# A two-block hybrid network: the MLA query projection regrouped by kind of column, six column blocks in place of eight

### What is the reference?

```python
def mla_attention(c_q, c_kv, k_rope, q_norm_g, w_uq, kv_norm_g, w_ukv, cos, sin):
    b_, l_, _ = c_q.shape
    q = (rms_norm(c_q, q_norm_g) @ w_uq).reshape(b_, l_, MLA_HEADS, QK_NOPE + QK_ROPE)   # 8 x (64 + 32)
    q_nope, q_rope = jnp.split(q, [QK_NOPE], axis=-1)
    q_rope = apply_rope(q_rope, cos[:, None, :], sin[:, None, :])
    ...
    qf = jnp.concatenate([q_nope, q_rope], axis=-1) * ((QK_NOPE + QK_ROPE) ** -0.5)
```

### Which lines change?

The weight w_uq is loaded by four transfers in place of one. In SBUF the 32 rotated columns of all eight heads stand first (256 columns), then the 64 plain columns of all heads (512 columns). TensorE computes six blocks of 128 columns in place of eight of 96: the first bank holds the rotated columns of all heads, banks two and three hold the plain ones. ScalarE copies the first bank with four operations (32 partitions, two heads each) and each of the others with two (64 partitions, two heads each). GpSimd waits for the first bank's copies only.

```diff
-MISC += ["uq%d" % _i for _i in range(4)] + ["kn%d" % _i for _i in range(8)] + ["vt%d" % _i for _i in range(3)]
+MISC += ["uq%d" % _i for _i in range(3)] + ["kn%d" % _i for _i in range(8)] + ["vt%d" % _i for _i in range(3)]
...
-            sp.dma_start(w_uq[:], d["w_uq"][0].rearrange("(c p) n -> p c n", p=P)).then_inc(s["mla_loaded"], 16)
+            for c in range(2):
+                uq = d["w_uq"][0][c * P:c * P + P, :].rearrange("p (h e) -> p h e", h=HEADS)
+                for c0, e0, e1 in ((0, NOPE, QK), (HEADS * ROPE, 0, NOPE)):
+                    sp.dma_start(w_uq[:, c, c0:c0 + HEADS * (e1 - e0)].rearrange("p (h e) -> p h e", h=HEADS),
+                                 uq[:, :, e0:e1]).then_inc(s["mla_loaded"], 16)
...
-            pe.wait_ge(s["mla_loaded"], 32)
+            pe.wait_ge(s["mla_loaded"], 80)
             pe.wait_ge(s["kv_normed"], 1)
-            for j in range(4):
+            for j in range(3):
                 b = open_bank("uq%d" % j)
                 for i in range(2):
                     for c in range(2):
-                        mm = pe.matmul(b[0:QK, i * ROWS:(i + 1) * ROWS], w_uq[:, c, (2 * j + i) * QK:(2 * j + i + 1) * QK],
+                        mm = pe.matmul(b[:, i * ROWS:(i + 1) * ROWS], w_uq[:, c, (2 * j + i) * P:(2 * j + i + 1) * P],
                                        cq_z[:, c, :], start=c == 0, stop=c == 1)
...
-                    for j in range(4):
+                    def two_blocks(j, rows):
+                        return bank("uq%d" % j)[rows, :].rearrange("p (h r) -> p h r", h=2)
+
+                    await_full(act, "uq0")
+                    for i in range(4):
+                        last = nc.scalar.copy(qT[NOPE:QK, i:HEADS:4, :], two_blocks(0, slice(i * ROPE, (i + 1) * ROPE)))
+                    last.then_inc(read_sem("uq0"), 1)
+                    for j in (1, 2):
                         await_full(act, "uq%d" % j)
-                        nc.scalar.copy(qT[0:QK, 2 * j:2 * j + 2, :], bank("uq%d" % j)[0:QK, :]
-                                       .rearrange("p (h r) -> p h r", h=2)).then_inc(read_sem("uq%d" % j), 1)
+                        for i in range(2):
+                            last = nc.scalar.copy(qT[0:NOPE, 4 * j - 4 + i:4 * j:2, :],
+                                                  two_blocks(j, slice(i * NOPE, (i + 1) * NOPE)))
+                        last.then_inc(read_sem("uq%d" % j), 1)
...
             pool.wait_ge(s["sc_ready"], 1)
-            for j in range(4):
-                await_read(pool, "uq%d" % j)
+            await_read(pool, "uq0")
```

### What does the profiler show before the change?

One profiled execution on the slowest core, in us unless ns is written; L12 is line 12 of the kernel. 1 busy time (PEld: TensorE's weight loads), 2 busy tenths in 40 slices (PEclk: granted clock), 3 DMA queues, 4 the chain that ended last, 5 costly groups with the idle time before them and its releaser, 6 DMA issues.

```text
span 883.5 us, 14135 instructions
## 1 busy us (share of the span) xinstructions
PE 871.3 (99%) x5946; PEld 797.2 (90%) x5946; DVE 599.6 (68%) x841; ACT 426.8 (48%) x613; POOL 113.5 (13%) x102
## 2 busy tenths in 40 slices
PE   8999999999999999999999999999999999999996
PEld 7997999998887988879999988889988899999885
DVE  5999995687486584787555554587986765555445
ACT  6645463456653874426444443345553554444320
POOL 0433630122002311011000000021100200000000
PEclk9999999999999999999999999999999999999998
DMA  9863666663254862447565555467543766566531
GB/s 317 243 187 92 192 180 168 181 177 111 96 167 144 257 172 95 142 144 242 188 191 181 180 191 189 144 207 237 174 146 114 240 194 182 181 186 191 190 120 47
DMA packets 116009, 154.18 MB, mean 175 GB/s; under 512 B 5392, under 2 KB 91819, under 8 KB 115915
## 3 DMA queue, kind: packets, MB, share of 16 engines
q1 hardware_dynamic: 114218, 148.31, 54.7%
q0 software_dynamic: 1728, 4.98, 1.8%
HBM read 151.44 MB, written 1.05 MB: 173 GB/s over the span
## 4 chain that ended last, share of the span: by engine, by line
PE 84%; DVE 12%; SPq 2%; DMA 1%; issue 1%; ACT 0%; DVEq 0%
PE acc L586 24%; PE acc L587 23%; PE acc L588 23%; DVE w_lo L1616 4%; DVE conv L1771 3%; PE acc L670 2%; PE acc L673 2%; PE acc L671 2%; DMA staged<-in_w_in 1%; PE misc L754 1%; SPq L466 1%; DVE sc_acc L1791 1%; DVE rope_t L1732 1%; PE misc L993 1%; PE acc L910 1%
## 5 line engine op out<-in xcount | busy, mean ns | idle before, releaser
L1616 DVE TENSOR_TENSOR w_lo<-staged,w_hi 128x1024 fp32r<-128x1024 f32 (+1 forms) x274 | 336.2, 1248 | 153.0 <-ACT w_hi L1198 152.2
L586 PE MATMUL acc<-x_hi,w_hi 128*128 128x256 f32 (+2 forms) x1288 | 366.0, 284 | 0.9 <-DVE m L1854 0.9
L587 PE MATMUL acc<-x_lo,w_hi 128*128 128x256 f32 (+2 forms) x1288 | 363.6, 282 | 0.0
L588 PE MATMUL acc<-x_hi,w_lo 128*128 128x256 f32 (+2 forms) x1288 | 361.1, 280 | 0.0
L1198 ACT CAST w_hi<-staged 128x1024 fp32r<-128x1024 f32 (+1 forms) x274 | 278.4, 1044 | 91.3 <-DMA staged<-in_ffn_w_down 45.9
L586 PEld LDWEIGHTS acc<-x_hi,w_hi 128*128 128x128 f32 x1288 | 241.6, 188 | 3.6 <-issue 1.9
L588 PEld LDWEIGHTS acc<-x_hi,w_lo 128*128 128x128 f32 x1288 | 243.7, 189 | 0.0
L587 PEld LDWEIGHTS acc<-x_lo,w_hi 128*128 128x128 f32 x1288 | 242.1, 188 | 0.7 <-issue 0.2
L586 PE MATMUL acc<-w_hi,h_hi 128*128 128x512 f32 (+1 forms) x176 | 67.0, 381 | 0.0
L587 PE MATMUL acc<-w_lo,h_hi 128*128 128x512 f32 (+1 forms) x176 | 66.9, 380 | 0.0
L588 PE MATMUL acc<-w_hi,h_lo 128*128 128x512 f32 (+1 forms) x176 | 66.9, 380 | 0.0
(11 more groups left out here) (391 smaller groups left out, 1178.2 us busy)
## 6 DMA issues: line engine op xcount, KB each, us to landing
staged<-in_ffn_w_gu SPq DMA_DIRECT2D x88, 512.0 KB, 3.6
staged<-in_w_in SPq DMA_DIRECT2D x58, 512.0 KB, 3.7
staged<-in_ffn_w_down SPq DMA_DIRECT2D x44, 512.0 KB, 3.5
staged<-in_gla_w_in SPq DMA_DIRECT2D x24, 512.0 KB, 3.7
staged<-in_moba_w_in SPq DMA_DIRECT2D x24, 512.0 KB, 3.9
staged<-in_w_o SPq DMA_DIRECT2D x8, 512.0 KB, 3.8
staged<-in_gla_w_out SPq DMA_DIRECT2D x8, 512.0 KB, 3.7
staged<-in_moba_w_out SPq DMA_DIRECT2D x8, 512.0 KB, 3.6
```

Of the source, the lines that this page charges most:

```text
L586: pe.matmul(dst, st_hi, mv_hi, start=start, stop=False)
L587: pe.matmul(dst, st_hi, mv_lo, start=False, stop=False)
L588: return pe.matmul(dst, st_lo, mv_hi, start=False, stop=stop)
L1616: nc.vector.tensor_tensor(lo, raw, hi, ALU.subtract).then_inc(split, 1)
```

### How fast was the old version?

| | before |
|---|---|
| device time, median of 3 runs | 885.58 us (885.23 to 885.6) |
| the profiled execution's own time | 885.2 us |
| its span | 883.5 us |
| TensorE matmul busy | 871.3 us (99%) |
| VectorE busy | 599.6 us (68%) |
| ScalarE busy | 426.8 us (48%) |
| GpSimd busy | 113.5 us (13%) |
| share of the chain that ended last: TensorE, VectorE | 84%, 12% |
| granted TensorE clock, mean | 0.997 |

### Faster or slower?

Slower: a run takes 0.56% more time than it did.

| | before | changed |
|---|---|---|
| median device time | 885.37 us (885.23 to 885.6, 5 runs) | 890.86 us (889.53 to 891.71, 5 runs) |
| ratio to before | | 1.0056, 95% interval 1.0044 to 1.0067 |
| span of the profiled execution | 883.5 us | 889.1 us |
| TensorE idle until VectorE's gating of m | 0.9 us | 2.9 us |
| slot 7's cast starts | 25.83 us | 29.36 us |

The changed kernel is slower by 5.5 us (890.86 against 885.37).

The account below looks back on a forecast made before the run. The prediction took TensorE and VectorE to bound the stretch, with the chain of waits through VectorE. It summed 0 from the matmuls, +2.7 us from the landings and 0 from the collisions to 888.2 us, range 884.2 to 891.5.

Parts of the forecast that it names:

- VectorE bounds the stretch up to 134 us, though TensorE looks full: From 30 to 134 us VectorE runs without a gap; the chain goes from a slot's landing to the gating of m.
- the saved matmuls only lengthen TensorE's wait and are alone worth nothing: Query matmuls: four of sixteen removed, about 1.8 us; TensorE then waits 2.7 us instead of 0.9 at the gating, gaining nothing.
- the short runs move the landings of slots 4 to 7 by 2.7 us: w_uq load ahead of slot 4: 4.9 us against 2.2, so landings and VectorE's chain move by about 2.7 us.
- TensorE is hardly stalled by slot 4: At slot 4: TensorE needs it only some 3 us after it is split, so it is hardly stalled itself.
- the earlier rotation costs the same elsewhere: GpSimd's rotation: starts some 4 us earlier, same twelve operations slow VectorE's small ones at another place; 0, 1.5 us either way.
- ScalarE's eight copies are hidden: Query copies on ScalarE: eight instead of four at about 0.58 us each, hidden in 3.8 us of idle time.
- collisions: GpSimd's rotation beside VectorE's small operations: a term of 0 in the sum, 1.5 us either way.
- the other way: Short runs cost little, earlier rotation meets fewer VectorE operations: up to 2.7 us off TensorE's wait, 883.5 us; chance faster 0.22.

### Why was the prediction right or wrong?

The main cause of the measured loss of 5.5 us is the way in which w_uq is loaded: 4096 runs of 128 and 256 bytes in place of 256 of 3072, ahead of slots on which VectorE's chain hangs. With these loads alone put into the kernel before, it took 890.11 us against 885.54; with four loads of long runs, 885.37 us; with the same short loads issued behind slot 13, the changed kernel took 884.39 us.

- **That VectorE bounds the stretch up to 134 us, though TensorE looks full: right.** VectorE's chain begins at the landing of slot 7, the last of the four slots loaded right behind w_uq, and ends at the gating of m (m<-acc,gates), for which TensorE waits. Slot 7 landed 3.53 us later and the gating of m came 3.38 us later; with a single load of w_uq in the changed kernel both were back (25.52 and 132.96 us) and TensorE's wait was what had changed.
- **That the saved matmuls only lengthen TensorE's wait and are alone worth nothing: right on the wait, and a cost was missed.** Four of sixteen are gone (5.3 us against 7.1), and with these blocks kept and w_uq loaded by one transfer again TensorE waited 2.6 us at the gating in place of 0.9, as forecast. The step that failed is "alone this is worth nothing": after a wait of that length the granted clock fell. There it stood at 0.58 and 0.56 from 134 to 138 us in the execution traced for it, and the kernel took 887.29 us (885.29 to 889.51) against 885.54. In the changed kernel the wait was 2.9 us and the lower clock cost 1.5 us; with six matmuls put into the wait the clock stayed at 1.00 and the time fell from 890.86 to 888.83 us. The Trainium skill ("TensorE: Matmul & The Clock Gate", What's actually happening) says that "the default state is throttled, and activity releases the throttle"; the traces agree. By that rule a forecast that lengthens a wait of TensorE has to price the clock too.
- **That the short runs move the landings of slots 4 to 7 by 2.7 us: right in direction, too small.** It measured 3.5. The forecast took 17 and 21 ns for each run from the dent that 256 short rows made in the DMA rate. It left out the queue: issuing the four loads kept it for 7.12 us in place of 0.43, and near 16 us the DMA engines were busy only half and a third of the time, with the slots' loads still unissued. Slot 7's load took as long to land once issued as before (9.84 us against 9.72) and was issued 3.41 us later. How the missing 0.8 us divides between the runs and the queue was not tried.
- **That TensorE is hardly stalled by slot 4: right.** It waited 0.56 us there, hidden by its lead, since the gating comes later anyway.
- **That the earlier rotation costs the same elsewhere: right.** GpSimd's rotation began at 79.20 us in place of 81.31, 2.1 us earlier where some 4 were forecast: TensorE reached the queries 1.3 us later. With w_uq loaded by one transfer it began at 77.49 us. The short convolution's operations fell from 1522 to 475 ns, the fourteen convolution operations beside it rose from 5.62 to 12.86 us, and VectorE's delay was the same on both sides of the stretch (3.5 and 3.4 us). One who compares those two rows alone would take the convolution for the cause; with the short loads issued later those fourteen took 18.00 us, and the kernel was the fastest measured (884.39 us).
- **That ScalarE's eight copies are hidden: right.** They took 2.3 and 2.3 us, and ScalarE's waits of 3.8 us for the banks fell to 0.5.

The sum was therefore 2.7 us where 5.5 were measured: 0.8 short in the landings (0.7 at the gating), 1.5 for the clock, and about 0.6 behind 380 us that no term explains and the traces only in part. The measured 890.9 us lies inside the stated range, to 891.5, by luck in part: the room there was left for collisions, which cost nothing, and what filled it were the queue and the clock, which had no term. Two figures of the prediction do not follow from its own terms, and nothing hangs on them: 885.6 and 2.7 make 888.3, not 888.2, and with 2.7 us of wait taken off the other way comes to 882.9, not 883.5.

### What carries over to other kernels?

Before a load is cut into short runs to save arithmetic, look at what stands behind it on its queue: the same 4096 runs cost the kernel before 4.6 us ahead of urgent slots, and the changed kernel nothing measurable once they were issued behind slot 13. Matmuls saved ahead of a wait for another engine only lengthen the wait, and a wait that grows from 0.9 to 2.6 us can lose time instead, by the lower clock after it (1.5 us in the changed kernel). So first move the engine that ends last, and where a wait can't be removed, a few matmuls into a free bank can keep the clock up, as six did here.

### What was not expected of the hardware?

- The clock fell about half a microsecond after the work had come back (at 138.0 us, the matmuls at 137.42), not during the wait, and stayed low until 141.4 us, through matmuls without a gap. In the traces waits of 0.9 and 1.07 us at the same place left it alone, waits of 2.6 and 2.9 us did not. Of the changed kernel's five executions the fastest (889.53 us) had a mean granted clock of 0.998, the others 0.992 to 0.996, so perhaps it does not fall every time.
- One operation on VectorE for one on GpSimd: a train of fourteen that takes 5.62 us alone took 12.86 us beside GpSimd's rotation, so moving GpSimd's work by 2 us moved the cost to other rows and changed no total (VectorE's busy time is 599.7 us against 599.6). In the kernel before the same train kept its 5.62 us beside GpSimd's first operation, which took 5.78 us.
- Issuing four transfers of short runs kept the queue 7.12 us early on, with the DMA engines full until near 16 us, and 3.90 us when issued from 30 us on; four of long runs kept it 2.30 us.
